# The first norm of a hybrid encoder block: a moved gain load, squares on two engines, a first weight chunk of its own, and its products in another order

## The chip, the core and the metric

The kernel runs on one core of one Trainium2 chip, in float32 throughout. The metric is the device time of one execution in microseconds (us), as the median of several runs. Five engines work side by side: TensorE (PE, with its weight loads listed apart as PEld), VectorE (DVE), ScalarE (ACT), GpSimd (POOL) and SyncE (SP), which here issues nearly all transfers. Each engine takes its own instructions in order, and the engines meet only at semaphores.

## The reference, cut to what matters

One row block of 256 tokens with 1,024 channels goes through a mixer and a mixture of experts:

```python
h = rmsnorm(x, g_mix)                     # x * rsqrt(mean(x*x) + 1e-5) * g_mix
u = h @ w_in                              # 1024 -> 5128 columns
cb, cc, cx, q, k, v, fl, gc, ga = split_cols(u)
y_conv = short_gated_conv(cb, cc, cx, conv_w) @ w_conv_o
y_attn = forgetting_attention(q, k, v, log_sigmoid(fl + b_f)) @ w_attn_o
x = x + (sigmoid(gc) * y_conv + sigmoid(ga) * y_attn) @ w_out
h2 = rmsnorm(x, g_ffn)
x = x + moe_ffn(h2, ...)                  # top 4 of 32 experts, clamped SwiGLU, biases
out = rmsnorm(x, g_final)
```

Only the first line, and the first 128 rows of the product after it, are touched by the change.

## The kernel before

**The front.** SP issues x in two row tiles of 128 tokens (512 KB each), then the gain g_mix spread over all partitions (512 KB), then w_in in pieces of 1 MB, each a ring slot with four chunks of 128 rows by 512 columns (`mixer_source`, `in_slot`). ACT sums the squares of each row tile in two halves of 512 columns (`squares`), DVE adds the halves (`root_of`), ACT takes the root, DVE the reciprocal, and DVE then writes h in two halves of a tile (L920). PE transposes each half into a PSUM bank (`turn_h`). ACT copies a bank out rounded to the short float32 form as the high part of h (L703), and DVE subtracts it from the bank to get the low part (L929). There are four such banks, i = 0 to 3; two belong to row tile 0 and two to row tile 1.

**The weights.** Each chunk c is split in the same manner: ACT rounds it to `w_high` (`high_part`), and a subtraction gives `w_low` (`low_part`, on DVE). For chunk 0 alone the subtraction is on POOL (L577), behind the constants that POOL makes one after another with a wait after each (`step`). DVE passes chunk 0's signal on, between its third and its fourth low part of h:

```python
for i in range(4):
    if i == 3:
        dve.wait_ge(first_low_ready, 1)
        dve.engine_nop().then_inc(low_ready, 1)
    dve.wait_ge(hT_high, i + 1)
```

**The products.** `products(c)` waits for `low_ready` to reach c + 1 and then makes 12 products for a chunk that is not token-major: high by high, high by low and low by high, for each of four blocks of 128 columns. There are 16 groups of chunks, `NCHUNK` = 112 chunks in all, whose order is a list written out by hand (`GROUPS`); four buffers (`NSPLIT`) hold the split chunks. Before the first of them PE fills its time with small bfloat16 products that nobody reads (`stay_warm`): `WARM_UP` = 36 at the start, and 8 after the transposes.

**What follows.** Attention, the short convolution and the gates run between the groups. Then come the second norm, the router and 32 experts one after another, each with 12 MB of weights in six transfers of 2 MB; ten places of 2 MB in the same ring hold them. A place is loaded again when the task that read it signals so (`gu_freed`, `down_freed`, `first_freed`); the first eight places become free as the mixer's chunks are split, the ninth with the last attention projection, the tenth with the router's logits. `squares_summed` counts the squares of all three norms; SP, POOL and DVE wait for values of it further down.

Of the kernel before, what the change touches and what calls it, by code (L numbers as in the profile page):

```python
# [27 lines left out]
P = 128  # L28
D = 1024
SEQ = 256  # L30
# [51 lines left out]
PROJ_USE = {"yc": 2 * W_IN_GROUPS, "ya": 2 * W_IN_GROUPS + 2, "x": 2 * W_IN_GROUPS + 4}  # L82
CHUNKS = [(g, k) for g, (kind, _, _) in enumerate(GROUPS) for k in range(4 if kind in ("yc", "ya") else KD)]
NCHUNK = len(CHUNKS)
WARM_UP = 36
NSPLIT = 4

PAIRS = HEADS // 2
# [41 lines left out]
def build(nc, x, g_mix, w_in, conv_w, b_f, w_conv_o, w_attn_o, w_out, g_ffn, g_ffn_cols, w_router,  # L130
          b_router, w_gate_up, b_gate_up, w_down, b_down, g_final, out):
    with ExitStack() as ctx:
# [41 lines left out]
        conv_t = at("conv_t", "gc", 4 * KB, [P, 4, SEQ])  # L174
        gate_c = at("gate_c", "gc", 0, [P, KD, SEQ])
        gate_a = at("gate_a", "ga", 0, [P, KD, SEQ])
        square0 = at("square0", "ga", 0, [P, 512])
        square1 = at("square1", "att", 0, [P, 512])
        square2 = at("square2", "w", 0, [P, 512])

# [105 lines left out]
        consts_made = sem("consts_made")  # L286
        small_loaded = sem("small_loaded")
        h_ready = sem("h_ready")
        bank_read_v = sem("bank_read_v")
        conv_ready = sem("conv_ready")  # L290
        pv_done = sem("pv_done")
# [151 lines left out]
        @block.sync  # L443
        def _(sp):
            for t in range(NT):
                sp.dma_start(x_res[:, t, :], x[0, P * t:P * t + P, :]).then_inc(x_loaded[t], 16)
                if t == 1:
                    sp.dma_start(g_mix_b[:, :], spread(g_mix, D)).then_inc(gmix_loaded, 16)
            for u in range(MIXER_USES):
                if u == 2:  # L450
                    sp.dma_start(w_fl[:, :, :], w_in_k[:, :, FORGET_COL:FORGET_COL + HEADS]).then_inc(small_loaded, 16)
                    sp.dma_start(bf_b[:, :], spread(b_f, HEADS)).then_inc(small_loaded, 16)
                    sp.dma_start(taps[:, :, :], conv_w).then_inc(small_loaded, 16)
                    sp.dma_start(br_b[:, :], spread(b_router, E)).then_inc(small_loaded, 16)
                if u >= NSLOT:
                    sp.wait_ge(low_ready, chunks_done(u - NSLOT))
                sp.dma_start(in_slot(u, 2 if u >= 2 * W_IN_GROUPS else 4), mixer_source(u)).then_inc(slot_loaded[u % NSLOT], 16)

            def weights(e, kind, i):
                return gu_k[e, i] if kind == "gu" else dn_k[e, i]  # L460

            def wait_until_used(e, kind, i):

                if kind == "gu":
                    sp.wait_ge(gu_freed if i < GU_UNITS - 1 else gu_ready, (GU_UNITS - 1) * e + i + 1 if i < GU_UNITS - 1 else e + 1)
                else:
                    sp.wait_ge(down_freed if i == 0 else down_ready, e + 1)

            def load_pieces(e, i, n, pieces):

                rows = pair_of_slots(place_slot(n)).rearrange("p (j n) -> p j n", j=DOWN_ROWS)
                source = dn_k[e, i].rearrange("p (j n) -> p j n", j=DOWN_ROWS)
                for lo, hi, signal in pieces:
                    sp.dma_start(rows[:, lo:hi, :], source[:, lo:hi, :]).then_inc(signal, 16)

            for u, (e, kind, i) in enumerate(UNITS):
                n = u % PLACES
                s = place_slot(n)
                if u < NSLOT // 2:
                    sp.wait_ge(low_ready, max(chunks_done(mixer_uses(s + a)[-1]) for a in range(2)))  # L480
                elif u == PLACES - 2:
                    sp.wait_ge(chunk_used, last_chunk(group("ya", 1)) + 1)
                elif u == PLACES - 1:
                    sp.wait_ge(merged_ready, 4)
                    sp.wait_ge(squares_summed, 2 * NT * 2)
                    sp.wait_ge(logits_ready, 1)
                elif u == PLACES:
                    sp.wait_ge(first_freed, 1)
                    load_pieces(e, i, n, ((0, 2, pieces_loaded[0]),))
                    wait_until_used(*UNITS[0])  # L490
                    load_pieces(e, i, n, ((2, 4, place_loaded(n)),))
                    continue
                else:
                    wait_until_used(*UNITS[u - PLACES])
                if (e, kind, i) == (E - 2, "down", 1):
                    load_pieces(e, i, n, ((0, 2, place_loaded(n)), (2, 4, pieces_loaded[1])))
                elif (e, kind, i) == (E - 1, "down", 1):
                    load_pieces(e, i, n, ((0, 2, place_loaded(n)), (2, 3, pieces_loaded[2]), (3, 4, pieces_loaded[3])))
                else:
                    sp.dma_start(pair_of_slots(s), weights(e, kind, i)).then_inc(place_loaded(n), 16)  # L500
            sp.wait_ge(plan_ready, 1)
            bodies = sp.value_load(plan_i[0:1, XCOLS:XCOLS + 1], min_val=0, max_val=XBODIES)
            with sp.If(bodies > 0):
                with sp.Fori(0, bodies) as xt:
                    for j in range(TPB):
                        e = sp.value_load(plan_i[0:1, bass.ds(xt * TPB + j, 1)], min_val=0, max_val=E - 1)
                        sp.wait_ge(down_ready, xt * TPB + (E + j))
                        for n in range(GU_UNITS + DOWN_UNITS):
                            source = gu_k[e, n] if n < GU_UNITS else dn_k[e, n - GU_UNITS]
                            at = extra_place(n)  # L510
                            sp.dma_start(pair_of_slots(place_slot(at)), source).then_inc(place_loaded(at), 16)
            sp.wait_ge(gu_ready, bodies * TPB + E)
            sp.dma_start(g_final_b, spread(g_final, D)).then_inc(gfinal_loaded, 16)
            for t in range(NT):
                for half in range(2):
                    cols = slice(512 * half, 512 * half + 512)
                    sp.wait_ge(final_ready, 2 * t + half + 1)
                    sp.dma_start(out[0, P * t:P * t + P, cols], x_res[:, t, cols]).then_inc(out_stored, 16)
            sp.wait_ge(out_stored, 16 * 2 * NT)
# [3 lines left out]
        def _(pool):  # L523
# [110 lines left out]
                               .broadcast_to([P, KD, E]), ALU.mult).then_inc(router_ready, 1)  # L634
            pool.wait_ge(logits_ready, 1)
            pool.dma_start(bias_down[:, :], b_down).then_inc(bdown_loaded, 16)
            pool.wait_ge(squares_summed, 2 * NT * 2)
            pool.memset(table[:, :, :, E:TCOLS], 0.0).then_inc(cleared, 1)

            pool.wait_ge(chosen_kept, 1)  # L640
# [4 lines left out]
        def _(act):  # L645
# [5 lines left out]

            def squares(which, t, half, scratch):

                done = 4 * which + (2 * t + half if which != 1 else 2 * half + t)
                if done:
                    act.wait_ge(squares_summed, done)
                row = ps[2 * t + half][:, :] if which == 2 else x_res[:, t, 512 * half:512 * half + 512]
                act.activation(scratch[:, :], row, ACT.Square,
                               accum_out=ss[:, which, t, half:half + 1]).then_inc(squares_summed, 1)
# [5 lines left out]

            def high_part(c):

                if c == 0 or use_of(c) != use_of(c - 1):
                    u = use_of(c)
                    act.wait_ge(slot_loaded[u % NSLOT], 16 * (u // NSLOT + 1))  # L670
                if c >= NSPLIT:
# [22 lines left out]
            load_table(ACT.Sqrt, 0)  # L694
            for t in range(NT):
                act.wait_ge(x_loaded[t], 16)
                for half in range(2):
                    squares(0, t, half, square0)
                root(0, t)
            for i in range(4):  # L700
                act.wait_ge(h_turned, i + 1)
                t, kk = i // 2, i % 2
                act.copy(hT[0][:, 4 * kk:4 * kk + 4, P * t:P * t + P],  # L703
                         ps[4 + i][:, :].rearrange("p (k n) -> p k n", k=4)).then_inc(hT_high, 1)
                if i == 1:
                    high_part(0)

            for c in range(1, NCHUNK + NSPLIT + 1):
                if c < NCHUNK:
# [150 lines left out]
        def _(dve):  # L860
# [7 lines left out]

            def root_of(which, t):

                dve.wait_ge(squares_summed, 4 * which + 2 * t + 2)
                dve.scalar_tensor_tensor(out=rstd[:, which, t:t + 1], in0=ss[:, which, t, 0:1], scalar=EPS * D,
                                         in1=ss[:, which, t, 1:2], op0=ALU.add, op1=ALU.add).then_inc(sumsq_ready, 1)
                dve.wait_ge(root_ready, NT * which + t + 1)
# [38 lines left out]


            for t in range(NT):
                root_of(0, t)
                dve.wait_ge(gmix_loaded, 16)
                for half in range(2):
                    cols = slice(512 * half, 512 * half + 512)
# [79 lines left out]
                   .then_inc(x2T_by_vector, 1)  # L999
            dve.wait_ge(partial_made, 1)  # L1000
            dve.tensor_copy(partial[:, :], ps[7][:, 0:SEQ]).then_inc(partial_ready, 1)
            dve.wait_ge(squares_summed, 2 * NT * 2)
            for t in range(NT):
                dve.scalar_tensor_tensor(out=rstd[:, 1, t:t + 1], in0=ss[:, 1, t, 0:1], scalar=EPS * D,
                                         in1=ss[:, 1, t, 1:2], op0=ALU.add, op1=ALU.add).then_inc(sumsq_ready, 1)
# [190 lines left out]
        def _(pe):  # L1196
# [9 lines left out]
            def products(c):  # L1206
# [9 lines left out]
                if kind in TOKEN_MAJOR:  # L1216
                    for t in range(NT):
                        high, low = (part[:, k, P * t:P * t + P] for part in a)
                        for i, (act_part, w_part) in enumerate(((high, wh), (high, wl), (low, wh))):
                            ins = pe.matmul(group_bank(g, t)[:, :], act_part, w_part[:, :], start=(k == 0 and i == 0),  # L1220
                                            stop=False, skip_group_check=True)
                else:
                    for m in range(4):
                        bank = group_bank(g, m // 2)[:, SEQ * (m % 2):SEQ * (m % 2) + SEQ]
# [78 lines left out]

            pe.wait_ge(consts_made, 1)
            stay_warm(ps[0], WARM_UP)
            for t in range(NT):
                turn_h(t)
            stay_warm(ps[2], 8)
            for c in range(NCHUNK):
                g, k = CHUNKS[c]  # L1310
                if c in (0, KD // 2):
                    pe.wait_ge(hT_low, 3 if c == 0 else 4)
                kind, half, _ = GROUPS[g]
                if kind == "yc" and half == 0 and k % 2 == 0:
                    pe.wait_ge(zlow_ready, k // 2 + 1)
# [298 lines left out]
```

## Time and profile before

| | us |
|---|---|
| median of 3 runs | 1131.55 |
| lowest and highest run | 1130.81, 1132.86 |
| the profiled execution's own time | 1130.83 |
| its span, first to last instruction | 1128.7 |
| PE busy in the span | 1042.9 (92%) |
| DVE busy | 300.2 (27%) |
| ACT busy | 229.5 (20%) |
| POOL busy | 72.4 (6%) |
| bytes moved | 437.15 MB, mean 387 GB/s |

The time outside the span is 2.13 us. Times in the rows below are counted from the span's start. In a profile "idle before <-X" is the time an engine stood still ahead of an instruction, and X what ended it. Matmul durations contain the way through the array, so consecutive ones overlap; their pitch, start to start, is what a stream of them costs.

### The profile page before, as it was taken

To read this page: it belongs to the slowest core of one execution; us is meant where nothing else is said; L and a number is where in the kernel's file an instruction comes from. 1 tells how busy PE (TensorE), PEld (TensorE's weight loads), DVE (VectorE), ACT (ScalarE), POOL (GpSimd) and SP (SyncE) were. 2 spreads that over 40 slices of the span, in tenths; PEclk is the share of its full clock that TensorE was granted. 3 is DMA by queue.
4 is the path that set the end of the run, shared out by engine and by line. 5 is a ranking of instruction groups with operands and counts; after the bars stand their busy time and mean duration, and the time that the engine had idled before them with its cause. 6 is when DMAs were issued, how large, how long until landed. Compare 5 with 4: busy or idle time off the path is not lost.

```text
span 1128.7 us, 13443 instructions
## 1 busy us (share of the span) xinstructions
PE 1042.9 (92%) x5704; PEld 520.0 (46%) x5704; DVE 300.2 (27%) x617; ACT 229.5 (20%) x532; POOL 72.4 (6%) x106
## 2 busy tenths in 40 slices
PE   8999999999999999998889899999989888889895
PEld 7988997443333333333333334433333333333342
DVE  5467666412121221212121121212121111121221
ACT  5456544311111111111111101111111010111112
POOL 3053722000000000000000000000000000000000
PEclk9999999999999999999999979999999999999998
DMA  9983545899999999999999999999999999999994
GB/s 330 386 311 119 208 165 214 330 410 428 427 427 428 427 428 427 429 428 427 427 429 428 428 429 427 429 427 427 427 428 429 427 430 426 427 427 429 428 424 193
DMA packets 44090, 437.15 MB, mean 387 GB/s; under 512 B 5376, under 2 KB 5376, under 8 KB 19200
## 3 DMA queue, kind: packets, MB, share of 16 engines
q1 hardware_dynamic: 43584, 435.23, 92.6%
q0 software_dynamic: 448, 1.06, 0.3%
q8 instruction: 47, 0.77, 0.3%
q14 instruction: 11, 0.09, 0.0%
HBM read 435.23 MB, written 1.05 MB: 387 GB/s over the span
## 4 chain that ended last, share of the span: by engine, by line
PE 53%; DMA 38%; DVE 3%; ACT 3%; issue 1%; POOL 1%; DVEq 0%; ACTq 0%; POOLq 0%
DMA ring<-in_w_gate_up 34%; PE ps L1445 19%; PE ps L1469 13%; PE ps L1228 9%; PE ps L1385 4%; DMA ring<-in_w_down 4%; PE ps L1416 2%; PE ps L1220 2%; PE ps L1394 1%; ACT act_T L804 1%; DVE w_low L880 1%; ACT p_sb L765 1%; PE ps L1454 1%; PE ps L1566 0%; DVE p_sb L988 0%
## 5 line engine op out<-in xcount | busy, mean ns | idle before, releaser
L1445 PE MATMUL ps<-ring,xsT 128*64 128x512 f32 x2048 | 462.0, 598 | 44.3 <-DMA ring<-in_w_gate_up 41.5
L1445 PEld LDWEIGHTS ps<-ring,xsT 128*64 128x64 f32 x2048 | 143.6, 137 | 332.2 <-issue 259.2
L1469 PE MATMUL ps<-ring,act_T 128*64 128x512 f32 x1024 | 227.0, 595 | 21.7 <-ACT act_T L804 20.3
L1469 PEld LDWEIGHTS ps<-ring,act_T 128*64 128x64 f32 x1024 | 70.8, 137 | 155.2 <-issue 127.2
L1084 DVE TENSOR_SCALAR glu<-ps 128x512 f32<-128x512 f32 x32 | 22.1, 692 | 428.2 <-PE ps L1445 428.2
L800 ACT ACTIVATE sig<-glu 128x512 f32<-128x512 f32 x32 | 20.2, 630 | 499.5 <-DVE glu L1084 499.5
L1228 PE MATMUL ps<-hT,w_high 128*128 128x256 f32 x576 | 108.5, 288 | 1.0 <-DVEq L925 0.7
L1095 DVE SCALAR_TENSOR_TENSOR ys_low<-ps,slot_gate,ys_high 128x512 fp32r<-128x512 f32 x32 | 24.0, 751 | 301.2 <-ACT ys_high L808 301.2
L880 DVE TENSOR_TENSOR w_low<-ring,w_high 128x512 fp32r<-128x512 f32 x111 | 87.4, 803 | 55.4 <-ACT w_high L673 55.0
L1228 PEld LDWEIGHTS ps<-hT,w_high 128*128 128x128 f32 x576 | 89.3, 191 | 2.3 <-DVE hT L929 1.0
L673 ACT CAST w_high<-ring 128x512 fp32r<-128x512 f32 x112 | 68.0, 619 | 70.1 <-PE ps L1228 59.2
L1228 PE MATMUL ps<-hT,w_low 128*128 128x256 f32 x288 | 81.4, 283 | 0.0
L1385 PEld LDWEIGHTS ps<-pick,x_res 128*128 128x128 f32 x544 | 66.6, 196 | 27.3 <-issue 26.0
L1385 PE MATMUL ps<-pick,x_res 128*128 128x128 f32 x544 | 72.9, 288 | 0.5 <-DVE pick L1061 0.5
L808 ACT ACTIVATE ys_high<-ps,slot_gate 128x512 fp32r<-128x512 f32 x32 | 22.0, 687 | 230.7 <-PE ps L1469 230.7
L1228 PEld LDWEIGHTS ps<-hT,w_low 128*128 128x128 f32 x288 | 55.0, 191 | 0.0
L787 ACT ACTIVATE xsT<-ps,g_ffn_row 128x128 f32<-128x128 f32 x136 | 38.8, 368 | 26.0 <-PE ps L1385 26.0
L1416 PE MATMUL ps<-ys_high,back 64*128 64x512 f32 x132 | 29.7, 444 | 1.6 <-DVE ys_low L1095 1.6
L1416 PE MATMUL ps<-ys_low,back 64*128 64x512 f32 x132 | 26.2, 390 | 0.0
L1394 PE MATMUL ps<-ident,act_sb 128*128 128x128 f32 x128 | 23.9, 310 | 0.0
L1394 PEld LDWEIGHTS ps<-ident,act_sb 128*128 128x128 f32 x128 | 17.9, 209 | 12.1 <-DVE act_sb L1090 11.3
L1090 DVE SCALAR_TENSOR_TENSOR act_sb<-lin,swi 128x512 f32<-128x512 f32 x32 | 22.2, 693 | 3.6
(239 smaller groups left out, 628.4 us busy)
## 6 DMA issues: line engine op xcount, KB each, us to landing
ring<-in_w_gate_up SPq DMA_DIRECT2D x128, 2048.0 KB, 41.9
ring<-in_w_down SPq DMA_DIRECT2D x61, 2048.0 KB, 42.9
ring<-in_w_in SPq DMA_DIRECT2D x20, 1024.0 KB, 14.3
ring<-in_w_down SPq DMA_DIRECT2D x5, 1024.0 KB, 40.9
ring<-in_w_out SPq DMA_DIRECT2D x4, 1024.0 KB, 5.5
ring<-in_w_conv_o SPq DMA_DIRECT2D x2, 1024.0 KB, 13.9
ring<-in_w_attn_o SPq DMA_DIRECT2D x2, 1024.0 KB, 14.0
x_res<-in_x SPq DMA_DIRECT2D x2, 512.0 KB, 4.2
```

What stands on the lines that cost most here:

```text
L673: act.copy(w_high[c % NSPLIT][:, :], chunk_in_ring(c)).then_inc(high_ready, 1)
L787: ins = act.activation(xsT[parity][:, 4 * half + k, :], bank[:, P * k:P * k + P], ACT.Copy, scale=g_ffn_row[:, i, j:j + 1])
L880: dve.tensor_tensor(w_low[c % NSPLIT][:, :], chunk_in_ring(c), w_high[c % NSPLIT][:, :].bitcast(F32), ALU.subtract).then_inc(low_ready, 1)
L1090: dve.scalar_tensor_tensor(out=act_sb[:, :], in0=lin[:, :], scalar=1.0, in1=swi[:, :], op0=ALU.add, op1=ALU.mult)\
L1095: dve.scalar_tensor_tensor(out=ys_low[:, :], in0=ps[7][:, :], scalar=slot_gate[:, parity, b:b + 1], in1=ys_high[:, :].bitcast(F32), op0=AL ...
L1220: ins = pe.matmul(group_bank(g, t)[:, :], act_part, w_part[:, :], start=(k == 0 and i == 0), stop=False, skip_group_check=True)
L1228: ins = pe.matmul(bank, w_part[:, cols], act_part[:, k, :], start=(k == 0 and i == 0 and m % 2 == 0), stop=False, skip_group_check=True)
L1385: ins = pe.matmul(bank[:, P * k:P * k + P], rows, pick[:, t, :], start=(t == 0), stop=(t == NT - 1))
L1394: ins = pe.transpose(bank[:, P * c:P * c + P], column, ident[:, :])
L1416: ins = pe.matmul(ps[2 * t + half][:, :], back[parity][rows, b, P * t:P * t + P], part[rows, :], start=False, stop=False, skip_group_check ...
L1445: ins = pe.matmul(bank[lo:lo + 64, :], xsT[parity][:, k, stationary], ring[:, s + k % GU_ROWS, 512 * g:512 * g + 512], start=(k == 0), sto ...
L1469: ins = pe.matmul(ps[7][64 * half:64 * half + 64, :], act_T[:, lo:lo + 64], w[:, 512 * half:512 * half + 512], start=(k == 0), stop=(k == ...
```

## The change

- The transfer of g_mix is issued after the first row tile of x instead of after the second.
- Each row tile's squares: columns 0 to 511 stay on ACT, columns 512 to 1023 go to DVE, as one multiplication of the row with itself that also sums. Each has its own scratch tile and its own semaphore; `squares_summed` now counts only the second and third norm, and every wait for it is lowered by 4.
- Chunk 0 of w_in comes as a transfer of 256 KB with its own semaphore, the other three chunks of its slot as one of 768 KB.
- ACT rounds chunk 0 before it copies the banks of h, no longer between the second and third.
- PE makes chunk 0's products in three passes over the four column blocks: w_high by high h, w_low by high h, then (after a wait for the third low part of h) w_high by low h. Ahead of chunk 0 it waits for the third high part of h in place of the third low part.
- 22 warm-up products instead of 36 at the start, and the 8 others between the two `turn_h`.

```diff
-WARM_UP = 36
+WARM_UP = 22
...
-                if t == 1:
+                if t == 0:
                     sp.dma_start(g_mix_b[:, :], spread(g_mix, D)).then_inc(gmix_loaded, 16)
...
+                if u == 0:
+                    sp.dma_start(in_slot(0, 4)[:, 0, :], mixer_source(0)[:, 0, :]).then_inc(first_loaded, 16)
+                    sp.dma_start(in_slot(0, 4)[:, 1:4, :], mixer_source(0)[:, 1:4, :]).then_inc(slot_loaded[0], 16)
+                    continue
...
             for t in range(NT):
                 act.wait_ge(x_loaded[t], 16)
-                for half in range(2):
-                    squares(0, t, half, square0)
+                for half in range(1):
+                    act.activation(square0[t][half][:, :], x_res[:, t, 512 * half:512 * half + 512], ACT.Square,
+                                   accum_out=ss[:, 0, t, half:half + 1]).then_inc(x_by_scalar, 1)
                 root(0, t)
+            high_part(0)
             for i in range(4):
                 act.wait_ge(h_turned, i + 1)
...
-                if i == 1:
-                    high_part(0)
...
             for t in range(NT):
-                root_of(0, t)
+                dve.wait_ge(x_loaded[t], 16)
+                row = x_res[:, t, 512:1024]
+                dve.scalar_tensor_tensor(out=square0[t][1][:, :], in0=row, scalar=1.0, in1=row, op0=ALU.mult, op1=ALU.mult,
+                                         accum_out=ss[:, 0, t, 1:2]).then_inc(x_by_vector, 1)
+                dve.wait_ge(x_by_vector, t + 1)
+                dve.wait_ge(x_by_scalar, t + 1)
+                finish_root(0, t)
                 dve.wait_ge(gmix_loaded, 16)
...
+                elif c == 0:
+                    passes = ((wh, a[0]), (wl, a[0]), (wh, a[1]))
+                    for i, (w_part, act_part) in enumerate(passes):
+                        if i == 2:
+                            pe.wait_ge(hT_low, 3)
+                        for m in range(4):
+                            bank = group_bank(g, m // 2)[:, SEQ * (m % 2):SEQ * (m % 2) + SEQ]
+                            ins = pe.matmul(bank, w_part[:, P * m:P * m + P], act_part[:, k, :],
+                                            start=(i == 0 and m % 2 == 0), stop=False, skip_group_check=True)
...
             stay_warm(ps[0], WARM_UP)
-            for t in range(NT):
-                turn_h(t)
+            turn_h(0)
             stay_warm(ps[2], 8)
+            turn_h(1)
             for c in range(NCHUNK):
                 g, k = CHUNKS[c]
-                if c in (0, KD // 2):
-                    pe.wait_ge(hT_low, 3 if c == 0 else 4)
+                if c == 0:
+                    pe.wait_ge(hT_high, 3)
+                if c == KD // 2:
+                    pe.wait_ge(hT_low, 4)
```

`finish_root` is what `root_of` did behind its wait. The line `pe.wait_ge(low_ready, c + 1)` at the top of `products` stands in both kernels, and so does the whole of POOL's order up to L577.

## Rows read from the trace of the kernel before

**Rows 1.** The page: shares of the chain that ended last, by engine.

```profile
PE 53%; DMA 38%; DVE 3%; ACT 3%; issue 1%; POOL 1%; DVEq 0%; ACTq 0%; POOLq 0%
```

**Rows 2.** Windows: stretch, length, busy of PE, PEld, DVE, ACT, POOL, PEclk, DMA share, GB/s.

```profile
210.00:215.00 5.00, 5.00 (x26) 1.72 (x24) 2.83 (x12) 1.33 (x6) 0.00 (x0) 1.00 0.45 143
...
300.00:400.00 100.00, 97.30 (x498) 39.91 (x496) 19.71 (x44) 13.89 (x36) 0.00 (x0) 1.00 1.01 427
```

**Rows 3.** Waits of PE and of the transfer queue: us in total, times, longest.

```profile
PE ps L1445 <- DMA ring<-in_w_gate_up: 41.5, 43, 1.2
...
SPq L474 <- PE ps L1445: 11.4, 2, 10.0
```

**Rows 4.** The chain of work, 1 to 14 us: start, us, what.

```profile
4.71 0.25 POOL iota_f L553
...
7.67 0.70 POOL stacked L566
8.42 0.61 POOL stacked L566
9.09 0.21 POOL stacked L566
...
9.79 0.11 POOL logits L568
...
10.52 0.46 POOL head_rows L571
...
11.06 0.21 POOL head_rows L573
...
11.71 1.29 POOL w_low L577
```

**Rows 5.** Timeline of DVE to 14 us: start, us, what [idle before <-releaser].

```profile
7.55 1.41 DVE L920 SCALAR_TENSOR_TENSOR h_tok<-x_res,rstd,g_mix_b 128x512 f32<-128x512 f32 x2 [0.89 <-DMA g_mix_b<-in_g_mix]
8.88 0.16 DVE L872 SCALAR_TENSOR_TENSOR rstd<-ss 128x1 f32<-128x1 f32 x1
...
9.51 1.42 DVE L920 SCALAR_TENSOR_TENSOR h_tok<-x_res,rstd,g_mix_b 128x512 f32<-128x512 f32 x2
10.84 1.88 DVE L929 TENSOR_TENSOR hT<-ps,hT 128x512 fp32r<-128x512 f32 x3
```

**Rows 6.** Timeline of ACT to 14 us.

```profile
5.09 0.19 ACT L658 ACTIVATION_READ_ACCUMULATOR square<-x_res 128x1 f32 x1
...
10.38 0.62 ACT L673 CAST w_high<-ring 128x512 fp32r<-128x512 f32 x1
```

**Rows 7.** Transfers: us from issue to landing, of w_in's first (issued at 2.17) and x's two (L446, at 0.79 and 1.2).

```profile
ring<-in_w_in SPq DMA_DIRECT2D x1, 1024.0 KB, 8.2
...
DMA to landing us min/median/max: 3.7/4.2/4.6
```

**Rows 8.** Timeline of POOL and of DVE, 77 to 84 us.

```profile
79.47 1.99 POOL L593 TENSOR_SCALAR conv_s<-u_pad,taps 128x256 f32<-128x256 f32 x1 [0.21 <-POOL conv_s L596]
81.56 0.92 POOL L595 TENSOR_SCALAR conv_t<-u_pad,taps 128x256 f32<-128x256 f32 x1
...
80.07 1.48 DVE L880 TENSOR_TENSOR w_low<-ring,w_high 128x512 fp32r<-128x512 f32 x2
81.48 1.38 DVE L974 SCALAR_TENSOR_TENSOR p_sb<-ps,c_q,causal 128x128 f32<-128x128 f32 x4
```

**Rows 9.** Timeline of PE to 14 us.

```profile
1.88 6.16 PE L1302 MATMUL ps<-ident 128*128 128x256 bf16 x36 [1.88 <-POOLq L543]
...
10.32 1.32 PE L1203 MATMUL ps<-ident,h_tok 128*128 128x128 f32 x8 [0.64 <-DVE h_tok L920]
...
13.24 0.48 PE L1228 MATMUL ps<-hT,w_high 128*128 128x256 f32 x2 [0.73 <-DVEq L925]
```

**Rows 10.** Timeline of PE, the warm-up products that touch 4 to 5 us and 7 to 7.5 us.

```profile
3.77 1.49 PE L1302 MATMUL ps<-ident 128*128 128x256 bf16 x6
...
6.79 0.93 PE L1302 MATMUL ps<-ident 128*128 128x256 bf16 x7
```

More of the change, by code:

```diff
@@ L176, in build @@
         gate_a = at("gate_a", "ga", 0, [P, KD, SEQ])
-        square0 = at("square0", "ga", 0, [P, 512])
+        square0 = [[at(f"square0_{t}{half}", ("ga", "att")[t], 2 * KB * half, [P, 512]) for half in range(2)]
+                   for t in range(NT)]
         square1 = at("square1", "att", 0, [P, 512])
@@ L288, in build @@
         h_ready = sem("h_ready")
+        x_by_scalar = sem("x_by_scalar")
+        x_by_vector = sem("x_by_vector")
+        first_loaded = sem("first_loaded")
         bank_read_v = sem("bank_read_v")
@@ L484, in _ @@
                     sp.wait_ge(merged_ready, 4)
-                    sp.wait_ge(squares_summed, 2 * NT * 2)
+                    sp.wait_ge(squares_summed, NT * 2)
                     sp.wait_ge(logits_ready, 1)
@@ L636, in _ @@
             pool.dma_start(bias_down[:, :], b_down).then_inc(bdown_loaded, 16)
-            pool.wait_ge(squares_summed, 2 * NT * 2)
+            pool.wait_ge(squares_summed, NT * 2)
             pool.memset(table[:, :, :, E:TCOLS], 0.0).then_inc(cleared, 1)
@@ L652, in squares @@
             def squares(which, t, half, scratch):
-                done = 4 * which + (2 * t + half if which != 1 else 2 * half + t)
+                done = 4 * (which - 1) + (2 * t + half if which != 1 else 2 * half + t)
                 if done:
@@ L666, in high_part @@
             def high_part(c):
-                if c == 0 or use_of(c) != use_of(c - 1):
+                if c == 0:
+                    act.wait_ge(first_loaded, 16)
+                elif c == 1 or use_of(c) != use_of(c - 1):
                     u = use_of(c)
@@ L869, in root_of, with finish_root @@
             def root_of(which, t):
-                dve.wait_ge(squares_summed, 4 * which + 2 * t + 2)
+                dve.wait_ge(squares_summed, 4 * (which - 1) + 2 * t + 2)
+                finish_root(which, t)
+            def finish_root(which, t):
                 dve.scalar_tensor_tensor(out=rstd[:, which, t:t + 1], in0=ss[:, which, t, 0:1], scalar=EPS * D,
@@ L1001, in _ @@
             dve.tensor_copy(partial[:, :], ps[7][:, 0:SEQ]).then_inc(partial_ready, 1)
-            dve.wait_ge(squares_summed, 2 * NT * 2)
+            dve.wait_ge(squares_summed, NT * 2)
             for t in range(NT):
@@ L1305, in _ @@
             stay_warm(ps[0], WARM_UP)
-            for t in range(NT):
-                turn_h(t)
+            turn_h(0)
             stay_warm(ps[2], 8)
+            turn_h(1)
             for c in range(NCHUNK):
                 g, k = CHUNKS[c]
-                if c in (0, KD // 2):
-                    pe.wait_ge(hT_low, 3 if c == 0 else 4)
+                if c == 0:
+                    pe.wait_ge(hT_high, 3)
+                if c == KD // 2:
+                    pe.wait_ge(hT_low, 4)
                 kind, half, _ = GROUPS[g]
```

## The prediction

> **What bounds the kernel now.** I read the page first. Its chain of work that ended last is PE for 53% and transfers for 38%, with POOL at 1% [rows 1]. The windows by stage then show where each rules: from 215 us on the transfers run at a full share, 427 GB/s [rows 2], and late in the kernel PE waits 43 times for expert weights [rows 3]. The stream can't start earlier than its places come free, though: between 210 and 215 us the share is 0.45, because the queue stands up to 10.0 us for the first expert's products (L1445) [rows 2, 3]. So the end is the moment at which PE reaches the first expert, plus a stream of fixed length. Ahead of that, PE has next to no slack: the chain runs through its products from 13.24 us on. A shift of the first product of chunk 0 should therefore arrive at the end one for one, and all that the change can do lies in that shift and in how fast the first chunks run.
>
> Next I read the chain in order of time, 1 to 14 us, because the change is there. It is not the norm. It is POOL, constant after constant, until w_low of chunk 0 at 11.71 us, 1.29 us long [rows 4]; PE's first product follows at 13.24, released by DVE's signal at L925 [rows 9]. The norm and the low parts of h end at 10.84 + 1.88 = 12.72 us [rows 5], about 0.3 us ahead of POOL's end at 13.00. w_high of chunk 0 is there at 10.38 + 0.62 = 11.00 us [rows 6], and POOL is not ready to take it until 11.71. Three of the edits shorten the norm or bring w_high earlier; none touches POOL's list.
>
> Last I read why POOL takes so long over copies of 32x32. One takes 0.21 us when nothing is beside it, at 9.09; those at 7.67 and 8.42 take 0.70 and 0.61 [rows 4], and both lie beside DVE's two h_tok instructions, 7.55 to 8.96 [rows 5]. The cast at 10.52 (0.46) ends at 10.98, as the second h_tok pair ends at 10.93. The memset at 9.79, inside that same pair, takes its 0.11. The same is seen later: a POOL instruction of 0.92 us takes 1.99 us until DVE's w_low pair ends at 81.55, and the next takes 0.92 beside a DVE instruction that reads PSUM [rows 8]. So a POOL instruction that reads SBUF and meets a DVE instruction with two SBUF inputs ends only some 0.1 us after it, and the next one is caught by the next DVE instruction. In all it costs POOL 0.49 + 0.40 + 0.25 = 1.14 us of its 11.71 (0.25: 0.46 less the 0.21 of L573, the nearest row).
>
> **The change part by part.**
>
> *The gain's load moved.* x's tiles land at 0.79 + 3.7 = 4.5 and 1.2 + 4.6 = 5.8 us [rows 7]; g_mix, third, ends DVE's wait at 7.55 [rows 5]. Third to second place is worth the distance between the two landings, 1.3 us for x's tile and up to 1.7 for g_mix: it lands at 5.8 to 6.2. x's second tile lands then at about 7.5. It is moved past nothing else.
>
> *Squares halved.* ACT's first half ends at 5.09 + 0.19 = 5.28 [rows 6]. No row shows DVE's new instruction; nearest is h_tok, 1.41/2 = 0.7 us, so 4.56 to 5.3. Root to h_tok takes 9.51 - 8.88 = 0.63 [rows 5], so tile 0's h could start at 5.95 and starts with g_mix, say 6.15; it ends at 7.55. Then comes the new 0.7 us on DVE for tile 1, to 8.25, root and reciprocal, and h of tile 1 at 8.93 instead of 9.51: 0.58 us earlier. The low parts of h end 3.21 us behind that start (12.72 - 9.51), at 12.14. If g_mix still landed at 7.5, tile 1's h would start at 10.3 and the low parts end at 13.5.
>
> *First chunk alone.* The first slot lands at 2.17 + 8.2 = 10.37 us, a hair before w_high [rows 6, 7]. A quarter of it could land by about 8.2. w_high is done at about 9.4 at best, 11.0 at worst. Either is hidden under POOL's list. The extra issue costs SP some 0.4 us, hidden too: the next slot is needed a chunk group later. Behind w_high on ACT stand the four copies of h; they need PE's transposes, and end well ahead of POOL.
>
> *High parts first.* `products(0)` still waits for `low_ready` at its head, and DVE gives that only after its third low part of h and POOL's w_low. When it comes, w_low and the third low part are both there. So the two new waits hold nothing and the passes cost the same 12 loads and products. Zero; it can't be less, because no product moves ahead of that wait, nor more, since the work is equal.
>
> *Warm-up.* The 36 products start 0.213 us apart at first ((1.49 - 0.42)/5) and 0.109 later ((0.93 - 0.27)/6) [rows 10], that is the 1.2 and the 2.4 GHz level; 6.16 us for 36 puts the step at about 6.0 us. With 22 they end at about 6.4. Cost zero if the clock then stays.
>
> *POOL's list, which no edit names.* DVE's instructions with two SBUF inputs are now six instead of four, and they lie where POOL copies. Going down the list with 0.26 us from copy to copy: the cast at 4.71 is held by the first square to 5.38 (+0.42). L558 then falls into h_tok at 6.15 (+0.21), the two L561 into h_tok's second half (+0.40) and the second square (+0.44). L563 runs free, 8.4 to 9.1. Two copies L566 are held by h_tok of tile 1 (+0.42, +0.38); the head_rows cast, now after 12 us, runs free, as DVE is reading PSUM (L929) by then. Sum 2.27 us, against 1.14 before: w_low starts 1.13 us later, at 12.84. One more copy caught (L563's third stands at the edge of h_tok at 8.93) adds up to 0.3. I take +1.2. The bound below, if the squares, which read one row twice, don't hold POOL: four copies held for 1.76 in all, +0.62. The bound above is +1.5.
>
> A rule of the Trainium skill bears on this bound: SBUF — State Buffer, section Who interferes with whom, states that a VectorE instruction with two SBUF inputs contends with a GpSimd instruction that reads SBUF, and one with at most one such input doesn't. By it the squares count among the holders, and the sum is +1.2, not +0.6. The rows agree for two different tiles (0.70 for 0.21); no row shows the same tile twice.
>
> *Sum.* Chunk 0's first product at 13.24 + 1.2 = 14.4 us, DVE's side being ready at 12.4. The profiled execution would go from 1130.83 to 1132.0. The median of runs stands 0.72 above that execution, so 1131.55 + 1.2 = **1132.8 us**.
>
> **Rivals.**
>
> *A: POOL isn't lengthened, and the norm decides.* If the holding were an accident of those copies, POOL's w_low would be ready by 13.0 or before, and the low parts of h at 12.14 would rule: first product at 12.4 to 12.5 us, 0.8 earlier, 1130.7 us. For it: DVE's and ACT's rows shorten by themselves. Against it: six held POOL instructions in the rows, and with POOL unlengthened but not shortened the gain is zero, 1131.5.
>
> *B: the clock falls before chunk 0 (the other side).* PE's last transposes end at about 8.93 + 2.13 = 11.1 (10.32 + 1.32 is 2.13 behind 9.51). The 8 warm products, which now fill the gap down to 0.73 us [rows 9], are moved ahead of them. PE stands from 11.1 to 14.4, 3.3 us. If it drops to 1.2 GHz, products of 256 columns go 0.213 us apart instead of 0.12; the start took 4.1 us (1.88 to 6.0) to come back, in which 19 products instead of 34 are made: 15 x 0.12 = 1.8 us. With the 1.2 that is 3.0, 1134.6 us. It decides from 1.1 us of loss on, one chunk at the low level. For it: the gap is far longer than that one. Against: no gap of the trace before a product shows a fall, though none is as long. The Trainium skill (TensorE: Matmul & The Clock Gate, section Part 1) states that idleness returns the clock to 1.2 GHz; no row here shows it.
>
> *C: the change doesn't reach the end.* Chunk 0 moves, and a later wait takes it up: 1131.5. Against: the stream's start hangs on PE.
>
> **How the numbers follow.** Forecast 0.62 (1132.2 to 1133.1 by its own terms), A 0.18, B 0.14, C 0.06. The range 1130.7 to 1134.5 takes in A's bound and reaches to B. A measurement of this kernel can tell about 0.2%, 2.3 us. Faster by more would need a first product at 10.9 us, before the low parts can exist: 0.03, for something unseen. Slower by more is B: 0.14. Within: 0.83.
>
> **What would show it.** Chain: still POOL down to L577, w_low at 12.5 to 13.2 us, and more of the copies L558, L561 and L566 at 0.5 to 0.7 us. h_tok from about 6.15 and 8.9. PE's first product at 14.1 to 14.8 us, released by DVE's signal. Products 0.12 us apart from the first: B is out; 0.21: B is in. Wrong altogether if w_low starts by 11.7 or earlier, or if the first expert's product does not move with chunk 0's.

## The result and the profile after

| | before | after |
|---|---|---|
| median of 13 runs, us | 1131.55 | 1133.8 |
| lowest and highest, us | 1130.05, 1132.86 | 1132.5, 1136.82 |
| the profiled execution's span, us | 1128.7 | 1133.6 |

The ratio of after to before is 1.0021, with a 95% interval of 1.0013 to 1.0029: the kernel became slower by 1.5 to 3.3 us. The forecast was 1132.8, with a likeliest case of 1132.2 to 1133.1 and a range of 1130.7 to 1134.5. The range holds the time; the likeliest case does not.

The profiled execution is 4.9 us longer than that of before. Where that comes from is read in three steps. First POOL's timeline to 14 us in the changed kernel, start and duration in us, to set beside [rows 4]:

```profile
4.71 0.55 POOL L561 CAST iota_f<-iota_i 128x65 f32<-128x65 int32 x1
...
6.68 0.82 POOL L569 COPY tasks<-ident 32x32 f32<-32x32 f32 x2
7.56 1.47 POOL L571 COPY thrice<-ident 32x32 f32<-32x32 f32 x3
9.09 1.77 POOL L574 COPY stacked<-ident 32x32 f32<-32x32 f32 x4
...
11.83 0.19 POOL L579 CAST head_rows<-ident 96x8 bf16<-96x8 f32 x1
12.10 0.48 POOL L581 TENSOR_TENSOR head_rows<-head_rows,ident 96x8 bf16<-96x8 bf16 x2
12.76 1.26 POOL L585 TENSOR_TENSOR w_low<-ring,w_high 128x512 fp32r<-128x512 f32 x1 [0.18 <-ACT w_high L683]
```

w_low of chunk 0 starts at 12.76 instead of 11.71: 1.05 us later, where 1.13 was forecast. L566, L569, L571 and L574 are the copies that the kernel before has at L558, L561, L563 and L566. The cast at 4.71, the L569 pair and the L571 triple are stretched; the head_rows cast has its 0.19. One thing is to be read with care. The last row names ACT's w_high as what ended POOL's idle time, and so the chain no longer shows POOL's list but ACT and the gain's transfer. Yet the idle time is the 0.18 us that stood there before, behind head_rows (12.10 + 0.48 = 12.58), and w_high of chunk 0 had been finished since 9.65. The name is the event nearest in time, not the cause.

Second, DVE's timeline to 15 us, beside [rows 5]:

```profile
4.48 0.69 DVE L931 SCALAR_TENSOR_TENSOR square<-x_res 128x512 f32<-128x512 f32 x1 [4.48 <-DMA x_res<-in_x]
...
6.66 1.43 DVE L939 SCALAR_TENSOR_TENSOR h_tok<-x_res,rstd,g_mix_b 128x512 f32<-128x512 f32 x2 [0.76 <-DMA g_mix_b<-in_g_mix]
8.02 0.69 DVE L931 SCALAR_TENSOR_TENSOR square<-x_res 128x512 f32<-128x512 f32 x1
...
9.38 1.41 DVE L939 SCALAR_TENSOR_TENSOR h_tok<-x_res,rstd,g_mix_b 128x512 f32<-128x512 f32 x2
10.71 1.88 DVE L948 TENSOR_TENSOR hT<-ps,hT 128x512 fp32r<-128x512 f32 x3
14.11 0.69 DVE L948 TENSOR_TENSOR hT<-ps,hT 128x512 fp32r<-128x512 f32 x1 [1.52 <-POOLq L586]
```

g_mix lands for h_tok at 6.66 instead of 7.55, but tile 1's h starts only 0.13 us earlier (9.38 for 9.51). The third low part of h ends at 12.59, and DVE then waits 1.52 us for POOL.

Third, PE's timeline to 16 us and its windows (stretch, length, busy of PE, PEclk, DMA share, GB/s; PEclk is the granted clock):

```profile
1.88 4.88 PE L1330 MATMUL ps<-ident 128*128 128x256 bf16 x22 [1.88 <-POOLq L551]
7.49 1.32 PE L1222 MATMUL ps<-ident,h_tok 128*128 128x128 f32 x8 [0.73 <-DVE h_tok L939]
...
10.19 1.32 PE L1222 MATMUL ps<-ident,h_tok 128*128 128x128 f32 x8 [0.51 <-DVE h_tok L939]
14.27 1.20 PE L1248 MATMUL ps<-hT,w_high 128*128 128x256 f32 x4 [2.77 <-DVEq L944]
```

```profile
11.00:13.00 2.00, 0.51 (x4) 1.00 1.24 302
13.00:14.00 1.00, 0.00 (x0) 0.81 0.79 164
14.00:20.00 6.00, 5.73 (x27) 0.50 1.03 386
20.00:22.00 2.00, 2.00 (x17) 0.89 1.05 385
203.00:205.00 2.00, 1.32 (x13) 0.94 0.95 410
205.00:208.00 3.00, 3.00 (x4) 0.50 0.94 333
```

The first product comes at 14.27 instead of 13.24 [rows 9], released by DVE's signal: 1.03 us, as forecast within 0.2. But PE has stood 2.77 us, the granted clock falls inside that stretch, and from 14 us to a little past 20 it is 0.50, the 1.2 GHz level. PE's timeline at the first expert, in the kernel before and in the changed one:

```profile
209.65 6.66 PE L1445 MATMUL ps<-ring,xsT 128*64 128x512 f32 x30
```

```profile
214.84 1.51 PE L1475 MATMUL ps<-ring,xsT 128*64 128x512 f32 x6
```

Of these 5.19 us, 1.03 are POOL's list, and the rest is clock: the fall at 13.6, and a second one at 204.8 us, in the router's part, which e8 below also has, with only a part of the change's warm-up edit in it. From the first expert to the end the two executions take 919.05 and 918.8 us: the stream of weights goes at 427 GB/s in both.

### The profile page after: what moved, and what is told of

Read it like the earlier page. It is cut to its first block, busy times and chain, and to the rows that moved or that the text cites. A ratio compares the mean times of both kernels' runs of the same rounds, so it can differ in the third digit from the quotient of the medians.

```text
span 1133.6 us, 13417 instructions
## 1 busy us (share of the span) xinstructions
PE 1045.7 (92%) x5690; PEld 522.1 (46%) x5690; DVE 297.0 (26%) x621; ACT 228.0 (20%) x528; POOL 73.7 (7%) x106
## 3 DMA queue, kind: packets, MB, share of 16 engines
HBM read 435.23 MB, written 1.05 MB: 385 GB/s over the span
## 4 chain that ended last, share of the span: by engine, by line
PE 57%; DMA 35%; DVE 3%; ACT 3%; issue 1%; SPq 0%; POOL 0%; DVEq 0%; ACTq 0%; POOLq 0%
DMA ring<-in_w_gate_up 30%; PE ps L1475 20%; PE ps L1499 14%; PE ps L1256 9%; PE ps L1415 4%; DMA ring<-in_w_down 4%; PE ps L1446 2%; PE ps L1239 2%; PE ps L1424 1%; ACT act_T L814 1%; DVE w_low L893 1%; PE ps L1596 1%; ACT p_sb L775 1%; PE ps L1484 1%; DMA g_mix_b<-in_g_mix 0%
## 5 line engine op out<-in xcount | busy, mean ns | idle before, releaser
L893 DVE TENSOR_TENSOR w_low<-ring,w_high 128x512 fp32r<-128x512 f32 x111 | 82.8, 757 | 62.7 <-ACT w_high L683 62.6
## 6 DMA issues: line engine op xcount, KB each, us to landing
ring<-in_w_in SPq DMA_DIRECT2D x19, 1024.0 KB, 14.2
```

The source lines that it names most:

```text
L893: dve.tensor_tensor(w_low[c % NSPLIT][:, :], chunk_in_ring(c), w_high[c % NSPLIT][:, :].bitcast(F32), ALU.subtract).then_inc(low_ready, 1)
```

## The experiments

Every kernel was profiled and then timed over five rounds beside the kernel before. The latter's median in these three jobs was 1131.83, 1132.44 and 1133.0 us, so the ratios are to be compared and not the times. Each profile is one execution.

| kernel | chunk 0 at | PE idle ahead of it | first expert | from chunk 0 to it | ratio, 95% interval |
|---|---|---|---|---|---|
| before | 13.24 | 0.73 | 209.65 | 196.4 | 1 |
| after | 14.27 | 2.77 | 214.84 | 200.6 | 1.0021, 1.0013 to 1.0029 |
| e1 gap filled | 14.27 | 0.16 | 210.72 | 196.4 | 1.0004, 0.9995 to 1.0014 |
| e2 warm part alone | 13.99 | 1.08 | 210.44 | 196.4 | 1.0007, 0.9997 to 1.0018 |
| e3 after, w_low early | 13.80 | 1.26 | 211.28 | 197.5 | 1.0013, 1.0001 to 1.0026 |
| e4 before, w_low early | 12.94 | 0.38 | 209.07 | 196.1 | 0.9996, 0.9987 to 1.0005 |
| e5 squares on ACT | 13.38 | 1.33 | 209.81 | 196.4 | 1.0002, 0.9993 to 1.0011 |
| e6 passes undone | 14.26 | 2.77 | 213.19 | 198.9 | 1.0017, 1.0008 to 1.0026 |
| e7 front reordered | 11.45 | (none) | 208.18 | 196.7 | 0.9971, 0.9960 to 0.9983 |
| e8 gap alone | 13.17 | 1.59 | 210.95 | 197.8 | 0.9995, 0.9985 to 1.0005 |
| e9 w_low after copies | 12.79 | 1.26 | 208.91 | 196.1 | 0.9988, 0.9980 to 0.9997 |
| e10 before, longer list | 15.03 | 1.90 | 211.52 | 196.5 | 1.0012, 1.0003 to 1.0022 |

**e1, the changed kernel with PE's gap filled.**

```diff
             turn_h(1)
+            stay_warm(ps[2], 24)
             for c in range(NCHUNK):
```

> The changed kernel with 24 more of the small bfloat16 products behind the second turn_h; at 0.11 us apart they fill 2.6 us of the 2.77 us that PE stands before chunk 0. Theory 1 (POOL's list moves chunk 0 by 1.03 us, and the fall to 1.2 GHz behind the idle stretch costs the rest): granted clock 1.00 from 10 to 21 us, chunk 0's products 0.12 us apart from the first, first product still at 14.2 to 14.4 us, total about 1.0 us above the kernel before (1132.6), so 1.0 to 1.3 us below the changed kernel. Rival (the excess over 1.03 us is not the clock's, but later waits'): total stays near 1133.8.

PE's timeline and windows:

```profile
11.32 2.78 PE L1330 MATMUL ps<-ident 128*128 128x256 bf16 x24
14.27 0.71 PE L1248 MATMUL ps<-hT,w_high 128*128 128x256 f32 x4 [0.16 <-DVEq L944]
```

```profile
14.00:20.00 6.00, 5.84 (x49) 5.76 (x49) 4.01 (x7) 3.18 (x6) 0.02 (x1) 1.00 1.02 384
```

The same first product, to the hundredth, and 49 products begin or run in the six microseconds instead of 27. The first expert comes 1.07 us later than before. The ratio fell from 1.0021 to 1.0004, 1.9 us; 1.0009 would be POOL's 1.03 us. The two intervals overlap, and they come from two jobs, so the size of what the filling gives is known only roughly from the times; that it removes the fall is in the rows.

**e6, the changed kernel with chunk 0's products in the old order.** The `elif c == 0` branch is taken out.

> The changed kernel with chunk 0's products in the old order, nothing else. Theory 1: the order is worth nothing, because the wait at the head of products comes first: chunk 0's first product at 14.2 to 14.3 us, its 12 products in the same time. The idle stretch of 2.8 us before it stays, so the clock should fall again in its profile (0.5 from about 14 us on for 3 to 6 us), total 1133.0 to 1134.5. Rival (the passes gain or cost something by themselves): the first product or the 12 products' time moves by more than 0.1 us.

```profile
14.26 0.76 PE L1247 MATMUL ps<-hT,w_high 128*128 128x256 f32 x2 [2.77 <-DVEq L944]
```

```profile
13.00:14.00 1.00, 0.00 (x0) 0.59 0.34 57
14.00:20.00 6.00, 5.74 (x27) 0.50 0.99 369
```

The order is worth nothing where it stands (14.26 for 14.27), and the fall is there again, in a second kernel with the 2.77 us. This execution has no second fall, so it prices the first one: its first expert comes at 213.19 against e1's 210.72, 2.47 us. The changed kernel took another 1.7 us between chunk 0 and the first expert (200.6 against 198.9), which is the second fall.

**e5, the changed kernel with the squares back on ACT.**

```diff
-                for half in range(1):
+                for half in range(2):
...
-                dve.scalar_tensor_tensor(out=square0[t][1][:, :], in0=row, scalar=1.0, in1=row, op0=ALU.mult, op1=ALU.mult,
-                                         accum_out=ss[:, 0, t, 1:2]).then_inc(x_by_vector, 1)
-                dve.wait_ge(x_by_vector, t + 1)
-                dve.wait_ge(x_by_scalar, t + 1)
+                dve.wait_ge(x_by_scalar, 2 * t + 2)
```

> The changed kernel with both halves of each row tile's squares back on ACT. Theory 1 (DVE's new instructions hold POOL's list): the cast at 4.71 us takes its 0.24 again, w_low starts at 11.9 to 12.1 us instead of 12.76, though h of tile 1 comes later (10.0 instead of 9.38); chunk 0 at 13.4 to 13.6 us, 0.7 to 0.9 us earlier than in the changed kernel. Rival (the moved g_mix, not the squares, lengthens the list): w_low stays at 12.6 or later and chunk 0 at 14.2. The total also hangs on the clock: 1131.9 with no fall, 2 to 3 us more with one.

POOL's timeline:

```profile
4.71 0.24 POOL L561 CAST iota_f<-iota_i 128x65 f32<-128x65 int32 x1
...
8.43 0.99 POOL L574 COPY stacked<-ident 32x32 f32<-32x32 f32 x4
...
11.85 1.27 POOL L585 TENSOR_TENSOR w_low<-ring,w_high 128x512 fp32r<-128x512 f32 x1 [0.18 <-POOL head_rows L581]
```

The cast has its 0.24 us back, and w_low starts at 11.85: of the 1.05 us, 0.91 go with the squares. Chunk 0 comes at 13.38, although tile 1's h is written half a microsecond later than in the changed kernel. The part that should have saved time is the one that cost it.

**e10, the kernel before with the four copies L566 made twice.**

> The kernel before with the four copies L566 made twice, 4 x 0.26 = 1.04 us more in POOL's list ahead of w_low, nothing else. Theory 1: chunk 0 at 14.2 to 14.3 us, as in the changed kernel, and the first expert 1.0 us later, 210.7, if the clock holds; PE then stands 1.8 us behind the 8 products, less than the 2.8 us of the changed kernel, so a fall is possible but less likely; total 1.0 us above the kernel before without one. Rival (POOL's list has slack): chunk 0 stays within 0.2 of 13.24.

Chunk 0 came at 15.03, not at 14.2 to 14.3: here g_mix landed late (h_tok at 8.16) and the doubled copies were held by more of h_tok, 1.91 us for the second four. The first expert moved with it, by 1.87 us for 1.79. No fall behind 1.90 us of standing. The list has no slack and the shift reaches the end, as theory 1 says; the size of it was forecast too small.

**e2 and e8, the warm-up part by itself.** Both are the kernel before with the 8 products moved between the two `turn_h`; e2 has 22 warm-up products, e8 keeps 36.

> The kernel before with only the warm-up part of the change: 22 products at the start, the 8 others between the two turn_h. PE then stands 1.6 us (11.64 to 13.24) before chunk 0 in place of 0.73. Theory 1: chunk 0 stays at 13.24 us, and if 1.6 us of standing is not enough for a fall the total is the kernel before's, 1131.5 (within 0.4). Rival (the smaller warm-up itself makes the clock fall, wherever the gap): granted clock 0.5 for some us from 13 us on and 1.5 to 3 us more, 1133 or above.

> The kernel before with its 36 warm-up products kept and only the 8 others moved between the two turn_h. PE then stands 1.6 us before chunk 0 and nowhere else longer than before. Theory 1 (what let the clock fall in the kernel with 22 products was its idle stretch of 2.2 us before the first transposes): no fall, chunk 0 at 13.24, total within 0.4 us of the kernel before. Rival (the 8 products behind the transposes are what holds the clock): granted clock 0.5 from about 13 us on, 1.5 us or more slower.

PE's timeline of e2, and its windows:

```profile
1.89 4.24 PE L1302 MATMUL ps<-ident 128*128 128x256 bf16 x22 [1.89 <-POOLq L543]
8.32 1.78 PE L1203 MATMUL ps<-ident,h_tok 128*128 128x128 f32 x8 [2.19 <-DVE h_tok L920]
9.89 1.92 PE L1302 MATMUL ps<-ident 128*128 128x256 bf16 x8
```

```profile
8.00:9.00 1.00, 0.68 (x5) 0.87 1.05 410
9.00:12.00 3.00, 3.00 (x15) 0.50 1.05 397
```

In e2 the clock fell after 2.19 us of standing ahead of the first transposes. It was back by chunk 0, but the transposes had been late and chunk 0 came 0.75 us after 13.24. That is nearer to the rival than to the theory as written: in this execution the smaller warm-up did harm by itself, with g_mix still third. In the total it can't be told from nothing (0.9997 to 1.0018). In e8 chunk 0 stood at 13.17 and nothing fell ahead of it, so behind the transposes the 8 products could be missed in this execution. Its windows in the router's part show something else:

```profile
200.00:203.00 3.00, 2.56 (x7) 0.75 1.01 377
203.00:204.00 1.00, 1.00 (x4) 0.50 0.89 344
204.00:206.00 2.00, 2.00 (x9) 0.77 0.89 354
```

This is the changed kernel's second fall, here worth 1.4 us (197.8 against 196.4), in a kernel that has of the change only the 8 moved products. So most of the change isn't needed for it; with two such falls in twelve executions, the record can't say more.

**e4 and e3, POOL's w_low ahead of the copies.** The three lines that make `w_low[0]` and signal it are moved ahead of the loop over `stacked`, in the kernel before (e4) and in the changed one (e3).

> The kernel before with the same move in POOL's list and nothing else. Theory 1: w_high comes at 11.0 us there, w_low ends at 12.3 to 12.5, the third low part of h at 12.72, first product at 12.85 to 13.0 instead of 13.24: 0.2 to 0.4 us faster, 1131.2. Rival (POOL's list is no bound in the kernel before): 13.24 and 1131.55 unchanged.

> The changed kernel with POOL's w_low of chunk 0 (and its signal) moved ahead of the four copies L574, so POOL makes it as soon as w_high is there. Theory 1 (POOL's list alone delays chunk 0): w_low ends by about 12.1 us, chunk 0's first product follows the third low part of h at 12.6 to 12.9 us, so the idle stretch is 1.1 to 1.4 us and no fall follows it; total 0.4 to 0.7 us below the kernel before, 1130.8 to 1131.1. Rival (the norm's side or the moved transfers hold chunk 0): first product stays above 13.5 us and the total above 1132.5.

e4 went as expected at the front: chunk 0 at 12.94, 0.30 earlier, first expert 0.58 earlier; in the total it can't be told from nothing. e3 missed. Its timelines of POOL and DVE:

```profile
9.84 1.45 POOL L573 TENSOR_TENSOR w_low<-ring,w_high 128x512 fp32r<-128x512 f32 x1 [0.78 <-ACT w_high L682]
```

```profile
9.41 2.43 DVE L938 SCALAR_TENSOR_TENSOR h_tok<-x_res,rstd,g_mix_b 128x512 f32<-128x512 f32 x2
```

POOL's instruction got in between the two halves of h_tok and held the second: the pair took 2.43 us instead of 1.42, its second instruction alone 1.76 instead of 0.75. Chunk 0 came at 13.80. PE stood 1.02 us between the two halves of the transposes and 1.26 us behind them; the clock fell at about 13.4 and cost another 1.1 us up to the first expert. Neither theory had the holding run this way round.

**e9 and e7, the same instruction behind the copies.** In e9 the three lines stand behind the loop over `stacked`, when DVE has turned to PSUM, and there are 27 warm-up products. e7 adds to that:

```diff
                     dve.engine_nop().then_inc(low_ready, 1)
+                    low_part(1)
...
-                if c < NCHUNK:
+                if 1 < c < NCHUNK:
                     low_part(c)
...
-                pe.wait_ge(low_ready, c + 1)
+                if c > 0:
+                    pe.wait_ge(low_ready, c + 1)
...
+                        if i == 1:
+                            pe.wait_ge(first_low_ready, 1)
                         if i == 2:
                             pe.wait_ge(hT_low, 3)
...
                 if c == 0:
                     pe.wait_ge(hT_high, 3)
+                    pe.wait_ge(high_ready, 1)
```

> The changed kernel with POOL's w_low of chunk 0 right behind the four copies L574 and 27 warm-up products; the wait at the head of products and DVE's order stay as changed. Theory 1: w_low ends at 12.3 to 12.5 us, chunk 0's first product at 12.7 to 12.9 us (0.4 to 0.5 before the kernel before), chunk 1's 1.45 later, and the three passes still gain nothing, since the head's wait comes first; the first expert at about 209.2 us. What e7 gained beyond that (first expert 208.18) is then its waits and DVE's order. Rival (the place in POOL's list was all of e7's gain): first expert at 208.4 us or earlier.

> The changed kernel with its idea carried through: POOL makes w_low of chunk 0 right behind the four copies L574 (about 10.95 us, when DVE no longer reads SBUF twice); PE waits for w_high and the third high part before the first pass, for POOL's signal before the second, for the third low part before the third; DVE makes w_low of chunk 1 ahead of the fourth low part of h; 27 warm-up products. Theory 1: first product at 11.6 to 11.8 us, chunk 1's products from 13.3 to 13.5 us instead of 14.68 in the kernel before, no idle stretch over 1 us behind the first transposes and no fall: 1.1 to 1.4 us faster than before. Rival (POOL's instruction and DVE's hold each other again, or a wait further down takes it up): chunk 1 at 14 us or later, or the first expert not earlier than before, gain under 0.5 us.

e9: chunk 0 at 12.79, first expert at 208.91, ratio 0.9988. The rival wanted 208.4 or earlier and is out: the place in POOL's list gives 0.74 us of e7's 1.47 at the first expert, and e7's waits and DVE's order the rest. PE's timeline of e7:

```profile
10.12 1.32 PE L1222 MATMUL ps<-ident,h_tok 128*128 128x128 f32 x8 [0.50 <-DVE h_tok L938]
11.45 0.74 PE L1251 MATMUL ps<-hT,w_high 128*128 128x256 f32 x4
12.53 0.74 PE L1251 MATMUL ps<-hT,w_low 128*128 128x256 f32 x4 [0.34 <-POOLq L577]
13.10 0.64 PE L1251 MATMUL ps<-hT,w_high 128*128 128x256 f32 x4
13.58 0.40 PE L1259 MATMUL ps<-hT,w_high 128*128 128x256 f32 x2
```

Now the passes do what their order suggests: the first runs at 11.45 while w_low is still being made, and chunk 1 starts at 13.58. In the kernel before it starts at 14.74, not at the 14.68 of the expectation. The first expert is 1.47 us earlier than before. The ratio, 0.9971 over six runs (1128.66 to 1130.02), is 1.9 to 4.5 us: more than the 1.1 to 1.4 expected, and at its lower end still more than the 1.47 of the front. What the rest is stays open.

## Why the prediction was right and where it was not

- *The end is the moment of the first expert plus a stream of fixed length*: held. In the seven kernels with no fall between them the way from chunk 0's first to the first expert's product is 196.1 to 196.5 us, whether chunk 0 comes at 12.79 or 15.03 (e7, whose chunk 0 is itself stretched, has 196.7). Rival C is out. The length is less fixed than the text took it: from the first expert to the end the profiled executions took 918.7 to 921.6 us, so single executions say little about one microsecond of total.
- *POOL's list lengthened by DVE's two-input instructions, 1.13 us*: held, 1.05 measured, 0.91 of it by e5 the squares. Which instructions would be held was forecast less well, and the misses cancel, so the closeness of the sum is in part luck. The same row read twice as both inputs holds POOL like two tiles (0.55 for 0.24 at the first cast). SBUF — State Buffer of the Trainium skill, section Who interferes with whom, states that a VectorE instruction with two SBUF inputs contends with a GpSimd instruction that reads SBUF; the trace agrees, here with one row as both inputs. The copy at 6.41, forecast to lose 0.21 us, ran free, since g_mix landed half a microsecond after the forecast. The L569 pair lost 0.35 us (0.82 for 0.47), where 0.84 was forecast; the L571 triple, forecast free, lost 0.75 (1.47 for 0.72).
- *The gain's move and the halved squares give tile 1's h 0.58 us*: mis-sized. It was 0.13. The second row tile of x came at 1.71 + 6.1 = 7.8 us and g_mix at 1.24 + 5.3 = 6.6, where 7.5 and 6.15 had been taken. It was hidden under POOL.
- *First chunk alone, hidden; passes worth zero*: held. w_high was done at 9.65 and not wanted until 12.76; undoing the passes moved nothing (e6), and letting them loose from the head's wait did (e7).
- *Warm-up at a cost of zero if the clock stays*: this is the step that failed. The text priced the shift without a fall into the forecast and gave the fall, rival B, 0.14. It fell in the profiles of both kernels that stand 2.77 us (after, e6), and didn't when the stretch was filled (e1). B's condition was met; its price was forecast as 1.8 us and was 2.47 in e6 against e1. The low level lasted 6.2 us behind the first product rather than the 4.1 us taken from the start of the trace. The median, 2.25 us above, lies between POOL's 1.03 and POOL's plus the fall's 3.5. So it seems that not every run paid the fall in full, and that the time lies in the range owes something to luck: the range ends at 1134.5, just below what the text gave a kernel with the fall, and POOL's part with the fall as measured would be 1135.1. The mean granted clock of each timed run, which is on record beside its time, points the same way: 0.9872 on average over e6's twelve runs, 0.9891 over the thirty of the kernel before in the same job. A stretch of 6.8 us at the low level (13.6 to 20.4) is worth 0.0030 of that mean, so by a rough estimate some two thirds of the runs had it; single runs of one kernel differ by 0.001 to 0.002 among themselves.
- *Rival A (POOL not lengthened)*: out by the row at 12.76. Of the six held POOL instructions that the text counts against it, the rows show four (0.70, 0.61, 0.46 and 1.99 us).

The prediction also read the trace of before too kindly. "No gap of the trace before a product shows a fall" and "no row here shows it" don't hold for the whole trace, of which these are PE's windows:

```profile
650.00:660.00 10.00, 7.88 (x24) 0.56 1.02 433
...
1120.00:1125.00 5.00, 0.10 (x2) 0.73 0.30 108
```

At the end PE's last product is over at 1120.1 us, and the clock is low from about 1122.3, 2.2 us into the standing. From about 651.2 to 665 us it is low too, in the routing before the second group of experts: PE had stood 1.67 us up to 648.0, then made small products, and stood 2.1 us more ahead of the expert's product at 659.7, which starts at the low level. All twelve profiles have a low stretch at 650 to 660 us. The shift from 0.73 to 3.3 us of standing that the prediction itself worked out deserved more than 0.14 by these rows.

Open: what decides whether the clock falls. It fell after 2.77 us of standing (twice), 2.19 (e2), and 1.02 and 1.26 with four transposes between (e3); it didn't after 1.90 (e10), 1.59 (e8) and 1.33 (e5). The second fall in the router's part came in two executions of twelve. There PE had stood 0.78 and 0.55 us in the changed kernel and 0.79 and 0.55 in e8, as long as in kernels where nothing fell.

## What to carry to other kernels

Before work is moved to an idle engine, look at which instructions of other engines it will hold there: the 0.7 us square cost nothing on DVE and 0.9 us on POOL, whose list of constants was the bound. Constants that are wanted late belong behind the one instruction that is wanted early, but not where that instruction holds someone else. And an idle stretch on PE that grows by two microseconds ahead of dense work is to be priced with a fall of the clock, or filled.

## What the runs showed of the hardware

- The hold between POOL and DVE runs both ways: h_tok held POOL's copies (0.70 for 0.21), and POOL's w_low held h_tok (e3, 2.43 for 1.42).
- The windows' clock column says 1.00 at the start of an execution although products go at the low level there. In e5 the 8 small products lie 0.21 us apart at 9 to 11 us ((1.89 - 0.42)/7), in the changed kernel 0.11, and the windows read 1.00 in both:

```profile
9.20 1.89 PE L1326 MATMUL ps<-ident 128*128 128x256 bf16 x8
```

```profile
9.00:11.00 2.00, 2.00 (x11) 1.00 1.05 402
```

  The pitch of a stream tells the level there. It also shows that 22 products are marginal: e5's clock rose only at about 11 us, behind all of them, where it had risen at about 6 us before.
